# Moving dots from the last U blocks into V, and their low parts to GpSimd

**Trace summary.** The page is one execution under the profiler, slowest core; times in us unless marked ns, Lnnn a source line. Parts: engine busy times, 40 slices in busy tenths (PEclk is TensorE's granted clock), DMA queues, the critical chain, the costliest instruction groups (busy, mean ns, idle before and its releaser), DMA issues.

```text
span 1080.3 us, 21206 instructions
## 1 busy us (share of the span) xinstructions
PE 1031.3 (95%) x6898; PEld 896.9 (83%) x6898; DVE 841.7 (78%) x2060; ACT 520.1 (48%) x1098; POOL 541.7 (50%) x544
## 2 busy tenths in 40 slices
PE   7999989999999998999999998679999999999996
PEld 6785685479999998999999997668788888888875
DVE  7917888629999967999999983457777788888876
ACT  4250135135555555555555554345555555555563
POOL 5991521246699998787878776451111122222000
PEclk9999999999999999999999999999999999999998
DMA  7430734263456556555556548778876888888652
GB/s 268 137 122 11 224 102 133 79 206 127 137 195 194 195 194 235 177 201 190 201 190 202 190 148 259 235 230 271 321 259 202 312 288 290 288 289 288 219 188 89
DMA packets 76741, 218.33 MB, mean 202 GB/s; under 512 B 11840, under 2 KB 21184, under 8 KB 76560
## 3 DMA queue, kind: packets, MB, share of 16 engines
q1 hardware_dynamic: 64736, 175.61, 47.7%
q0 software_dynamic: 11520, 41.95, 13.2%
q10 hardware_dynamic: 432, 0.14, 0.1%
HBM read 211.15 MB, written 4.73 MB: 200 GB/s over the span
## 4 chain that ended last, share of the span: by engine, by line
PE 55%; POOL 22%; issue 13%; DVE 4%; DMA 2%; SPq 1%; ACT 1%; POOLq 0%; ACTq 0%; DVEq 0%
PE bank L1014 30%; PE bank L908 16%; POOL parts L1983 14%; PE bank L980 5%; POOL u_got L1993 1%; PE bank L1041 1%; PE bank L755 1%; DMA raw<-in_blocks 1%; PE bank L774 1%; PE bank L687 1%; DMA u_got<-in_u_rows,row_more 1%; POOL c_pow L1919 1%; POOL pool_tmp L436 1%; POOL pool_tmp L438 1%; DMA iota<-in_consts 1%
## 5 line engine op out<-in xcount | busy, mean ns | idle before, releaser
L1074 ACT ACTIVATE parts<-raw 128x512 fp32r<-128x512 f32 x532 | 335.2, 632 | 374.8 <-PE bank L908 227.8
L908 PE MATMUL bank<-xw,parts 128*128 128x240 f32 (+1 forms) x3456 | 416.6, 279 | 19.7 <-POOL parts L1983 18.8
L908 PEld LDWEIGHTS bank<-xw,parts 128*128 128x128 f32 x3456 | 402.3, 190 | 23.1 <-issue 23.1
L1983 POOL TENSOR_TENSOR parts<-raw,parts 128x512 fp32r<-128x512 f32 x277 | 357.7, 1298 | 124.0 <-ACT parts L1074 118.2
L1014 PE MATMUL bank<-parts,w_hi 128*128 128x512 f32 x992 | 305.6, 389 | 3.1 <-DVE w_lo L1828 1.6
L1852 DVE TENSOR_TENSOR parts<-raw,parts 128x512 fp32r<-128x512 f32 x248 | 167.1, 690 | 76.6 <-ACT parts L1074 70.8
L1014 PEld LDWEIGHTS bank<-parts,w_hi 128*128 128x128 f32 x992 | 185.9, 188 | 43.0 <-DVE parts L1852 2.8
L1014 PE MATMUL bank<-parts,w_lo 128*128 128x512 f32 x496 | 193.0, 389 | 0.0
L2031 POOL DMA_INDIRECT v_got<-in_blocks,row_u x32 | 36.0, 1126 | 154.4 <-DVE acc_s L1845 116.3
L1014 PEld LDWEIGHTS bank<-parts,w_lo 128*128 128x128 f32 x496 | 93.1, 188 | 19.5
L1768 DVE TENSOR_SCALAR hot_g<-bank,idx_t 128x128 f32<-128x128 f32 x256 | 101.7, 397 | 0.0
(11 more groups left out here) (350 smaller groups left out, 1049.0 us busy)
## 6 DMA issues: line engine op xcount, KB each, us to landing
raw<-in_blocks SPq DMA_DIRECT2D x272, 512.0 KB, 3.8
w_ring<-in_w_in SPq DMA_DIRECT2D x5, 2048.0 KB, 8.9
w_ring<-in_w_out SPq DMA_DIRECT2D x2, 2048.0 KB, 8.0
s_samp<-in_state SPq DMA_DIRECT2D x8, 256.0 KB, 5.4
rows_ln<-in_rows SPq DMA_DIRECT2D x4, 512.0 KB, 6.7
out_hg_sample<-s_samp SPq DMA_DIRECT2D x8, 256.0 KB, 4.1
wglu<-in_w_glu SPq DMA_DIRECT2D x1, 1024.0 KB, 5.2
rows_emb<-in_rows SPq DMA_DIRECT2D x2, 512.0 KB, 4.8
```

Source lines behind the costliest of these rows:

```text
L908: last = mm(b[:, 0:cols], w[:, a, :], xw[:, x, c, 0:cols], start=(c == 0 and (a, x) == (0, 0)), stop=(c == DC - 1 and a == 1))
L1074: A(parts[:, q % 4, 0, :], raw[:, (s + 2) % 4, (q % 2) * 512:(q % 2 + 1) * 512], ACT.Copy).then_inc(hi_ready, 1)
L1983: G.tensor_tensor(parts[:, q % 4, 1, :], raw[:, (q // 2 + 2) % 4, (q % 2) * 512:(q % 2 + 1) * 512], parts[:, q % 4, 0, :].bitcast(F32), AL ...
```

**Old kernel.**

| quantity | value |
|---|---|
| median of three runs | 1084.22 us (1083.95 to 1087.08) |
| the profiled execution's own time | 1082.8 us |
| span of its trace | 1080.3 us |
| TensorE busy | 1031.3 us (95%) |
| VectorE busy | 841.7 us (78%) |
| GpSimd busy | 541.7 us (50%) |
| ScalarE busy | 520.1 us (48%) |
| DMA | 218.33 MB, mean 202 GB/s |
| granted clock of TensorE | 0.997 |

**Computes.**

```python
def block(xt):
    q = jnp.dot(xt, w_q).reshape(PEER_BLOCK, PEER_HEADS, 2, PEER_DHALF)
    s = jnp.einsum('thcd,hcnd->thcn', q, keys)
    s1, i1 = lax.top_k(s[:, :, 0], PEER_TOPK)
    s2, i2 = lax.top_k(s[:, :, 1], PEER_TOPK)
    ...
    sc, ci = lax.top_k(cand, PEER_TOPK)
    e = (jnp.take_along_axis(i1, ci // PEER_TOPK, axis=-1) * PEER_NKEYS
         + jnp.take_along_axis(i2, ci % PEER_TOPK, axis=-1))
    g = jax.nn.softmax(sc, axis=-1)
    a = jax.nn.gelu(jnp.einsum('thkd,td->thk', u_tab[e].astype(F32), xt))
    return jnp.einsum('thk,thkd->td', g * a, v_tab[e].astype(F32))
```

**Modification.** GpSimd makes both low parts of every U block (`vector_low` is always false). One more dot stands in the routing blocks (21 in place of 20), at block 108; the tail has three dots, at blocks 114, 116 and 118, whose rows are fetched at GpSimd's blocks 110, 111 and 112. The other 24 dots are in V, at blocks 2, 4, 6, 7, 9, 11, 12 and so on to 41, three in each five blocks; their fetches begin when GpSimd has made its last low part.

```diff
--- before.py
+++ after.py
@@ -53,12 +53,12 @@
 GROUPS = ND // 4
 G_ROUND = U_ROUND + G_FIRST // 4
 SUM_AT = 112
-GROUP_DOTS = 20
+GROUP_DOTS = 21
 TAIL_FIRST = G_FIRST + GROUPS
 U_DOTS = {G_FIRST + 3 * j: j for j in range(GROUP_DOTS)}
-TAIL_DOTS = {b: GROUP_DOTS + b - TAIL_FIRST for b in range(TAIL_FIRST, NK - 2)}
+TAIL_DOTS = {TAIL_FIRST + 2 + 2 * k: GROUP_DOTS + k for k in range(3)}
 V_FIRST = GROUP_DOTS + len(TAIL_DOTS)
-V_DOTS = {2 + 3 * (j - V_FIRST): j for j in range(V_FIRST, FETCHES)}
+V_DOTS = {2 + 5 * ((j - V_FIRST) // 3) + (0, 2, 4)[j % 3]: j for j in range(V_FIRST, FETCHES)}
 
 
 def slot(j):
@@ -70,7 +70,7 @@
 
 
 def vector_low(b):
-    return TAIL_FIRST < b < NK
+    return False
 SPREAD_AT = GROUPS - 6
 GELU_AT = 11
 ADD_AT = 48
@@ -2009,15 +2009,11 @@
                     low_part(U_ROUND + b // 4, 2 * (b % 4) + 1)
                 if b - 2 in U_DOTS and U_DOTS[b - 2] + 2 < GROUP_DOTS:
                     fetch_u(U_DOTS[b - 2] + 2)
-                if b == TAIL_FIRST - 1:
+                if b == TAIL_FIRST - 2:
                     pool.wait_ge(rows_known, 1)
-                    for j in range(GROUP_DOTS, GROUP_DOTS + 2):
-                        fetch_u(j)
-                if b - 2 in TAIL_DOTS:
-                    fetch_u(TAIL_DOTS[b - 2] + 3)
-                if b - 1 == TAIL_FIRST:
-                    fetch_u(GROUP_DOTS + 2)
-            for j in range(V_FIRST + 3, FETCHES):
+                if TAIL_FIRST - 2 <= b <= TAIL_FIRST:
+                    fetch_u(GROUP_DOTS + b - TAIL_FIRST + 2)
+            for j in range(V_FIRST, FETCHES):
                 fetch_u(j)
```

**Effect.** New time over old: 0.9891, so faster.

The changed kernel takes 1073.04 us (median of four runs, 1071.4 to 1074.33), the kernel before 1084.13 us beside it. The ratio is 0.9891 with a 95% interval of 0.9868 to 0.9913, so the change saves about 11 us.

What follows compares the result with a forecast made beforehand. The prediction took the tail to be bound by a loop around the dots, and V's tight place to be the DMA: 1084.2 - 18.8 (tail idle time) + 1 (three fetches) + 3 (forty V blocks) = 1069 us, range 1064 to 1076.

Steps and rivals of the forecast that it cites:

- The tail is a loop of dot, fetch, GpSimd's low part and VectorE's low part: U's last sixteen blocks: each operation waits for the one before, leaving TensorE idle 18.8 us between 640 and 722 us.
- Nearly all of the 18.8 us of idle time goes: U's tail: with GpSimd making both halves and no dot in the way, TensorE's waits for low parts nearly vanish.
- the 1 us charged for three fetches: Entry of U's tail: three fetches find GpSimd with little reserve, charged at 1 us.
- GpSimd alone keeps TensorE full, and its three fetches cost 1 us: U's tail: GpSimd needs 2.6 us a block for both halves, as seen without gaps earlier in U; fetches add 1 us.
- VectorE has room for 4.5 dots in 20 us of V: V: 4.5 dots of 1.2 us bring VectorE from 14.9 to about 17.5 us busy in 20, which still fits.
- The DMA is tight at 314 GB/s, and that costs 3 us in forty blocks: V's first forty blocks: weights and rows need an estimated 314 GB/s, against 279 before; charged at 3 us.
- The 250 GB/s of the way to a slower kernel: V: DMA gives only 250 GB/s, blocks take 3.36 us, 27 us lost, time 1093 us; chance of slower 0.03.
- the price of a rate of 325 GB/s: V before the change: at 325 GB/s TensorE lost about 1.6 us in 20; at 282 it had no gap.

**Why the prediction was right, and where it was not.**

The main cause of the measured gain is that most dots (VectorE's products with the fetched rows) and their fetches are gone from the tail (the last sixteen U blocks), where each of them took a turn with GpSimd's work. With them moved and the low parts left as before, the kernel took 1068.9 us; with the low parts moved to GpSimd alone it took 1082.2 us, which can't be told from before (ratio 0.999, 0.9976 to 1.0004). The tail, from U block 111 to the first V product, went from 69.5 to 46.7 us, and V (the V blocks behind the tail, to the end of the span) gave 11.2 us of these 22.8 us back. That leaves 11.6 us from U block 111 on, against 11.1 us between the medians.

1. *The tail is a loop of dot, fetch, GpSimd's low part and VectorE's low part.* In the kernel before this is so: 1.22 + 0.96 + 1.27 + 0.69 us and the hops between them make the 4.47 us of a block. But opening the loop by giving GpSimd both low parts, with all dots left in the tail, left a block at 4.46 us, because a dot and GpSimd's low parts don't run at the same time. With the tail's dots then cut to 64 of 1024 columns, and every fetch and wait kept, a block took 3.66 us and the kernel 1072.8 us. So both cost the tail time: the dots, and their fetches with 0.96 us of GpSimd each.
2. *Nearly all of the 18.8 us of idle time goes.* Right, and too small: with the 1 us charged for three fetches the tail was to give 17.8 us, and it gave 22.8. The idle column leaves out what TensorE loses at each stop inside its busy time (2.93 us for a block after a stop, 2.72 us for one in a stream) and the stop ahead of V. The time between the starts of blocks, 4.47 against 2.7 us, was the row to take.
3. *GpSimd alone keeps TensorE full, and its three fetches cost 1 us.* Right in the tail: one gap of 0.27 us in the 17 blocks from U block 111 on. But it wasn't free. With the dots moved and VectorE making the second low parts as before, the kernel was 4 us faster than the changed one: the first row of V came sooner (5.6 us after its fetch in place of 7.3 us; why is open), and behind TensorE's gap, then of 2.56 us in place of 4.24, the clock stayed at full speed.
4. *VectorE has room for 4.5 dots in 20 us of V.* Right: in a run without gaps in V (the dots three blocks later, the reloads spread out) it was busy 16.6 to 17.7 us of 20.
5. *The DMA is tight at 314 GB/s, and that costs 3 us in forty blocks.* This is the step that failed. V lost 11.2 us, and not to the mean rate of weights and rows: with the dots three blocks later and the reloads of the last stage (four loads of 512 KB) spread out, the kernel took 1059.1 us, the DMA moved 302 to 315 GB/s through 80 us of dots in V, and TensorE had no gap. The 250 GB/s of the way to a slower kernel are refuted by that too. The loss was two events. The prediction looked at the mean rate and not at the first row. In the kernel before, the rows for V's first three dots had been fetched in the tail; in the changed one the first fetch is issued at 702.4 us, and VectorE, which works in order, stands in the dot until 709.6 us. TensorE's gap of 4.24 us behind it and the slow clock that follows cost about 7 to 8 us: with the dots three blocks later alone the kernel took 1064.8 us. The other event is the burst of the four reloads at V block 20, between the weights on one queue. It was there before and cost 1.56 us; the prediction took this gap for the price of a rate of 325 GB/s, but with the low parts moved alone 351 GB/s went by in the same place without a gap. With the denser dots the gap is 4.03 us, and slow clock follows. With these loads alone spread over later rounds the kernel took 1065.0 us.

That 1073.0 us lies in the forecast range, 1064 to 1076 about 1069, is in part luck, because the two errors have opposite signs: the gain in the tail was put 5 us too small, and the loss in V 8 us too small.

**What to carry to other kernels.**

Moving work off a bound stage needs two looks at the stage that receives it: the mean load, and the first piece, whose data has to be under way before an engine that works in order comes to it. A stall is priced by the time from block to block, not by the idle column alone. When two engines alternate, an opened wait can bring nothing if they can't run side by side; look for instructions that have become longer without having changed.

**What the runs showed of the hardware that was not expected.**

- VectorE's dots and `w_lo` instructions and GpSimd's work shut each other out here. Beside GpSimd's low parts the same dot took 2.42 us in place of 1.22, a fetch beside a dot 1.76 us in place of 0.96, and the two `w_lo` instructions ahead of V took 5.34 us while GpSimd made four low parts back to back, in place of 0.81 us in the kernel before. The Trainium skill (SBUF — State Buffer, Who interferes with whom) says that a VectorE instruction with two inputs in SBUF contends with a GpSimd instruction that reads SBUF, and that one waits until the other has finished. For the dot and GpSimd's low parts the trace agrees, with 2.42 us in place of 1.22; and the dot with 64 columns in the place of 1024 shortened the turn of the two engines from 4.46 to 3.66 us.
- TensorE's clock fell after idle times of 4.47, 4.24, 4.16, 4.03 and 3.57 us in V, and not after 2.56 and 1.56 us. It is not a matter of that length alone: near 430 us an idle time of 2.60 us stands in several traces, and the eight matmuls behind it took 2.08 us in the changed kernel, with a granted clock of 0.64 over 4.1 us, and 1.16 us in the kernel before, with 1.00.
- The DMA kept up 302 to 315 GB/s for 80 us in V, with weights and fetched rows side by side, while TensorE had no gap, and 351 GB/s for 20 us in another run.
